# Result rows loaded while the overflow blocks run, and overflow rows merged by indirect transfers

### Which function is being tuned?

```python
T, D = 512, 1024            # tokens, width
N_EXPERTS, TOP_K, D_EXPERT = 32, 2, 256
...
    grp = jnp.argmax(grp_probs, axis=-1)
    p_grp = jnp.take_along_axis(grp_probs, grp[:, None], axis=-1)[:, 0]
...
    top_p, top_e = lax.top_k(jax.nn.softmax(in_grp, axis=-1), TOP_K)
    weights = p_grp[:, None] * top_p / jnp.sum(top_p, axis=-1, keepdims=True)
    expert_id = grp[:, None] * EXPERTS_PER_GROUP + top_e
...
        a = jax.nn.silu(xb @ w_gate[e]) * (xb @ w_up[e])
        return (a @ w_down[e]) * wb[:, None].astype(xb.dtype)
...
        x = x + gate2[:, None, :] * hierarchical_moe(
            h, w_group[l], b_group[l], w_router[l], b_router[l],
            w_expert_gate[l], w_expert_up[l], w_expert_down[l])
    return rms_norm_2(x, final_norm_g)
```

### What was edited?

- A second table y_over takes the scatters of the overflow blocks; y_rows takes those of the main blocks alone.
- The eight loads of y_rows into r12 wait for the scatters of the main blocks only, no longer for those of the overflow blocks.
- After its overflow loop GpSimd issues eight indirect transfers (four tiles, two choices), each over 128 rows of r12; an index beyond the table leaves the row as it is, so that only overflow rows are written over. The sums wait for these transfers.
- Overflow blocks take weight slots that do not lie under r12, and the final gains move to a place of their own under the last weights of slot 0.
- VectorE computes the eight index columns in the router with two more instructions.
- Both tables are filled early, during the first block's feed-forward part, by 16 transfers of 512 KB from x.

```diff
@@ -466,6 +466,7 @@
 
         xn_rows = nc.dram_tensor("xn_rows", (T, D), F32).ap()
         y_rows = nc.dram_tensor("y_rows", (2 * T * 2, D // 2), F32).ap()
+        y_over = nc.dram_tensor("y_over", (2 * T * 2, D // 2), F32).ap()
         xn = raw[:, :].rearrange("p (t n) -> p t n", t=NT)
         tri_r, one_r, Aa = route[:, 0:P], route[:, P:P + 2], route[:, P + 2:2 * P + 2].rearrange("p (t n) -> p t n", t=NT)
         last = len(split_pieces()) % 2
@@ -476,7 +477,7 @@
         yb = AR(13824, D).rearrange("p (u n) -> p u n", u=2)
         tab3 = AR(14848, TAB3_N)
         at = [14848 + TAB3_N]
-        final_g = gu_h[:, 0:D]
+        final_g = AR(8192, D)
 
         def AT(n):
             at[0] += n
@@ -610,8 +613,8 @@
 
         def over_slot(v):
 
-            s = (NE - WS + v) % NSLOT
-            return s, 16 * len(range(s, NE, NSLOT))
+            up, down_ = (4, 5, 2, 1)[v], (4, 5, 2, 6)[v]
+            return up, 16 * len(range(up, NE, NSLOT)), down_, 16 * len(range(down_, NE, NSLOT))
 
         def SPsq(f):
 
@@ -656,6 +659,10 @@
                     expert_dn(0)
                 slot, loaded, _ = raw_slot(p)
                 sp.dma_start(slot, wp[n]).then_inc(loaded, 16)
+                if 40 <= n < 56:
+                    rows, c = (y_rows, y_over)[(n - 40) // 8], n % 8
+                    sp.dma_start(rows[256 * c:256 * c + 256].rearrange("(a b) n -> a (b n)", b=8),
+                                 x[128 * (c % 4):128 * (c % 4) + 128].rearrange("(a b) n -> a (b n)", b=4)).then_inc(S("rows_filled"), 16)
                 if n == 0:
                     sp.dma_start(smw, smw_d).then_inc(S("tables_loaded"), 16)
                 if p == ("om", 0):
@@ -723,23 +730,22 @@
                 for v in range(WS):
                     with sp.If(WS * i + v < blocks):
                         e = sp.value_load(bexp_i[0:1, bass.ds(WS * i + v, 1)], min_val=0, max_val=NE - 1)
-                        s, _ = over_slot(v)
+                        s, _, sd, _ = over_slot(v)
                         sp.wait_ge(S("up_ready"), NE - WS + WS * i + v + 1)
                         sp.dma_start(wgu[s].rearrange("p (o n) -> p o n", o=1),
                                      wexp[bass.ds(e, 1), :, 0:2 * PIECE].rearrange("o p n -> p o n")).then_inc(S(f"gu_loaded{s}"), 16)
                         sp.wait_ge(S("y_ready"), NE - WS + WS * i + v + 1)
-                        sp.dma_start(wdn[s].rearrange("p (o n) -> p o n", o=1),
-                                     wexp[bass.ds(e, 1), :, 2 * PIECE:WE].rearrange("o p n -> p o n")).then_inc(S(f"down_loaded{s}"), 16)
+                        sp.dma_start(wdn[sd].rearrange("p (o n) -> p o n", o=1),
+                                     wexp[bass.ds(e, 1), :, 2 * PIECE:WE].rearrange("o p n -> p o n")).then_inc(S(f"down_loaded{sd}"), 16)
             sp.wait_ge(S("up_ready"), 28)
             sp.dma_start(X[:, :], x_spill).then_inc(S("x_back"), 16)
             sp.wait_ge(S("y_ready"), NE)
             sp.dma_start(final_g, tab3_d[:, TAB3_N:TAB3_N + D]).then_inc(S("tables_loaded"), 16)
             for u in range(2):
                 sp.wait_ge(S(f"y_stored{u}"), 16 * (NE // 2))
-            sp.wait_ge(S("over_stored"), blocks + 1)
             for t in range(NT):
                 for k in range(2):
-                    sp.dma_start(r12[:, t, k, :], y_rows.rearrange("(k t p h) n -> t k p (h n)", k=2, t=NT, p=P)[t, k]).then_inc(S((f"first_picked{t}", f"tile_loaded{t}")[k]), 16)
+                    sp.dma_start(r12[:, t, k, :], y_rows.rearrange("(k t p h) n -> t k p (h n)", k=2, t=NT, p=P)[t, k]).then_inc(S(f"tile_loaded{t}"), 16)
             for t in range(NT):
                 sp.wait_ge(S("out_ready"), t + 1)
                 parts = [slice(0, 512), slice(512, D)] if t == NT - 1 else [slice(0, D)]
@@ -865,12 +871,12 @@
                 pool.indirect_dma_start(xg(v), None, xn_rows, bass.IndirectOffsetOnAxis(ap=index, axis=0),
                                         bounds_check=T - 1, oob_is_err=False).then_inc(S(f"xg_loaded{v}"), 16)
 
-            def scatter(u, index):
-
-                pool.indirect_dma_start(y_rows, bass.IndirectOffsetOnAxis(ap=index, axis=0), yb[:, u, :], None,
+            def scatter(u, index, rows):
+
+                pool.indirect_dma_start(rows, bass.IndirectOffsetOnAxis(ap=index, axis=0), yb[:, u, :], None,
                                         bounds_check=4 * T - 1, oob_is_err=False).then_inc(S(f"y_stored{u}"), 16)
 
-            pool.sem_inc(S("over_stored"), 1)
+            pool.wait_ge(S("rows_filled"), 16 * 16)
             for b in range(AHEAD):
                 gather(b, slot_i[0:BS, b:b + 1])
             for b in range(NE + 3):
@@ -879,7 +885,7 @@
                     gather(b % AHEAD, slot_i[0:BS, b + AHEAD:b + AHEAD + 1])
                 if b >= 3:
                     pool.wait_ge(S("y_copied"), b - 2)
-                    scatter((b - 3) % 2, pair_i[:, b - 3:b - 2])
+                    scatter((b - 3) % 2, pair_i[:, b - 3:b - 2], y_rows)
             pool.wait_ge(S("bexp_ready"), 1)
             blocks = pool.value_load(nblk_i[0:1, :], min_val=0, max_val=OVER)
             with pool.Fori(0, OVER // WS) as i:
@@ -894,9 +900,14 @@
                         gather(v, idxc[0:BS, v:v + 1])
                         pool.wait_ge(S("y_copied"), b + 1)
                         pool.sem_inc(S("gather_turn"), 1)
-                        scatter(v % 2, idxp[:, v:v + 1])
+                        scatter(v % 2, idxp[:, v:v + 1], y_over)
                         pool.wait_ge(S(f"y_stored{v % 2}"), 16 * (NE // 2) + 32 * i + 16 * (v // 2) + 16)
-                        pool.sem_inc(S("over_stored"), 1)
+            for t in range(NT):
+                for k in range(2):
+                    pool.wait_ge(S(f"tile_loaded{t}"), 48)
+                    pool.indirect_dma_start(r12[:, t, k, :], None, y_over.rearrange("(r h) n -> r (h n)", h=2),
+                                            bass.IndirectOffsetOnAxis(ap=over_i[:, 4 * k + t:4 * k + t + 1], axis=0),
+                                            bounds_check=2 * T - 1, oob_is_err=False).then_inc(S(f"merged_rows{t}"), 16)
             for t in range(NT):
                 pool.wait_ge(S("ss_f"), t + 1)
                 if t in TILE_BANKS:
@@ -2094,6 +2105,8 @@
             own(dve.tensor_tensor(w1c, pg, gsum, ALU.mult))
             own(dve.tensor_tensor(w2c, w1c, e2, ALU.mult))
             own(dve.tensor_copy(nblk_i, nblkf))
+            own(dve.tensor_scalar(over_f, slots, float(NE * BS), 8.0 * T, ALU.is_lt, ALU.mult))
+            own(dve.scalar_tensor_tensor(over_i, second, 8.0 * T, over_f, ALU.add, ALU.add))
             dve.wait_ge(S("ended_summed"), 1)
             own(dve.tensor_scalar(bexpf, OB[:, 0:OVER], float(NE - 1), None, ALU.min))
             dve.tensor_copy(bexp_i[:, :], bexpf).then_inc(S("bexp_ready"), 1)
@@ -2168,9 +2181,8 @@
                 ins.then_inc(S("out_ready"), 1)
 
             def summed_here(t):
-                dve.wait_ge(S(f"first_picked{t}"), 16)
+                dve.wait_ge(S(f"merged_rows{t}"), 32)
                 own(dve.scalar_tensor_tensor(Xv[:, t, :], r12[:, t, 0, :], w1c[:, t:t + 1], Xv[:, t, :], ALU.mult, ALU.add))
-                dve.wait_ge(S(f"tile_loaded{t}"), 32)
                 dve.scalar_tensor_tensor(Xv[:, t, :], r12[:, t, 1, :], w2c[:, t:t + 1], Xv[:, t, :], ALU.mult, ALU.add).then_inc(S("x_final"), 1)
 
             summed_here(0)
@@ -2883,20 +2895,19 @@
                         pe.wait_ge(S("act_whole"), b + 1)
                         pe.wait_ge(S("act_copied"), b - 1)
                         act_turned(u, turned_by_matmul)
-                        pe.wait_ge(S(f"down_loaded{s}"), before + 16 * i + 16)
+                        pe.wait_ge(S(f"down_loaded{sd}"), before_down + 16 * i + 16)
                         pe.wait_ge(S("act_copied"), b + 1)
                         pe.wait_ge(S("y_copied"), b - 1)
-                        down(b, u, s)
+                        down(b, u, sd)
             pe.wait_ge(S("x_back"), 32)
             pe.wait_ge(S("diagonals_ready"), 1)
             for t, banks in TILE_BANKS.items():
                 for half in range(2):
                     pe.matmul(banks[half][:, :], ident, Xv[:, t, half * 512:(half + 1) * 512], start=True, stop=False)
             for n, (t, banks) in enumerate(TILE_BANKS.items()):
-                pe.wait_ge(S(f"first_picked{t}"), 16)
+                pe.wait_ge(S(f"merged_rows{t}"), 32)
                 for half in range(2):
                     pe.matmul(banks[half][:, :], weight_diag[:, n, 0, :], r12[:, t, 0, half * 512:(half + 1) * 512], start=False, stop=False)
-                pe.wait_ge(S(f"tile_loaded{t}"), 32)
                 for half in range(2):
                     ins = pe.matmul(banks[half][:, :], weight_diag[:, n, 1, :], r12[:, t, 1, half * 512:(half + 1) * 512], start=False, stop=True)
                 ins.then_inc(S("tile_summed"), 1)
```

(4 more changed lines are left out.)

### What does the profiler show before the change?

How to read it: one execution, slowest core, us unless ns; L and a number is a source line. 1 busy time by engine, 2 the same in 40 slices (tenths; PEclk the granted TensorE clock), 3 DMA queues, 4 the chain that set the end, 5 groups by cost and what they waited for, 6 DMA issues and landing times.

```text
span 1598.0 us, 21257 instructions
## 1 busy us (share of the span) xinstructions
PE 1503.4 (94%) x8338; PEld 1188.7 (74%) x8338; DVE 782.5 (49%) x1490; ACT 454.9 (28%) x734; POOL 588.3 (37%) x486
## 2 busy tenths in 40 slices
PE   7999999999999999999999999999999989977885
PEld 6978887878888888877888988775788766544442
DVE  5475657387786863245605602445313354432334
ACT  4342334342222313252414332442223211100001
POOL 5551222434545444553533154510254313321222
PEclk9999999999999999999999999999999999988898
DMA  4250110335445442222322022310143799999995
GB/s 174 104 199 27 53 54 1 132 132 199 170 179 190 182 161 105 105 113 79 112 79 80 27 83 102 115 54 1 43 169 139 302 354 365 370 397 367 394 409 208
DMA packets 37348, 260.92 MB, mean 163 GB/s; under 512 B 7280, under 2 KB 7920, under 8 KB 13184
## 3 DMA queue, kind: packets, MB, share of 16 engines
q1 hardware_dynamic: 31488, 251.13, 41.4%
q0 software_dynamic: 5760, 8.41, 1.7%
HBM read 252.69 MB, written 17.30 MB: 169 GB/s over the span
## 4 chain that ended last, share of the span: by engine, by line
PE 83%; DVE 6%; issue 5%; ACT 2%; POOL 2%; DMA 1%; DVEq 0%; SPq 0%; ACTq 0%; POOLq 0%
PE G L2214 13%; PE G L2216 12%; PE G L2215 12%; PE SA L2802 4%; PE G L2802 4%; PE SA L2214 3%; PE SA L2216 3%; PE SA L2215 3%; PE PB L2216 3%; PE PB L2215 3%; PE PB L2214 3%; PE OB L2411 2%; POOL wl L770 1%; PE PB L2810 1%; PE SA L2682 1%
## 5 line engine op out<-in xcount | busy, mean ns | idle before, releaser
L770 POOL TENSOR_TENSOR wl<-raw,wh 128x512 fp32r<-128x512 f32 x352 | 476.3, 1385 | 676.0 <-ACT wh L925 666.3
L925 ACT ACTIVATE wh<-raw 128x2048 fp32r<-128x2048 f32 x90 | 172.3, 1914 | 270.9 <-PE SA L2216 142.6
L2214 PE MATMUL G<-Hh,wh 128*128 128x512 f32 x544 | 216.4, 398 | 2.6 <-DVE arena L1617 1.4
L2216 PE MATMUL G<-Hh,wl 128*128 128x512 f32 x544 | 212.8, 391 | 0.0
L2215 PE MATMUL G<-Hl,wh 128*128 128x512 f32 x544 | 212.4, 391 | 0.0
L1694 DVE SCALAR_TENSOR_TENSOR arena<-arena,st 128x256 f32<-128x256 f32 x144 | 132.9, 923 | 5.1
L2214 PEld LDWEIGHTS G<-Hh,wh 128*128 128x128 f32 x544 | 102.5, 188 | 23.4 <-issue 2.2
L2216 PEld LDWEIGHTS G<-Hh,wl 128*128 128x128 f32 x544 | 102.4, 188 | 22.2
L2215 PEld LDWEIGHTS G<-Hl,wh 128*128 128x128 f32 x544 | 102.6, 189 | 19.5
L865 POOL DMA_INDIRECT raw<-xn_rows,arena x38 | 36.6, 963 | 131.2 <-PE G L2818 107.5
L2214 PE MATMUL G<-wh,Hh 128*128 128x256 f32 x256 | 77.6, 303 | 1.1 <-POOL wl L770 1.0
(11 more groups left out here) (535 smaller groups left out, 3087.4 us busy)
## 6 DMA issues: line engine op xcount, KB each, us to landing
raw<-in_pieces_dram SPq DMA_DIRECT2D x91, 1024.0 KB, 4.8
arena<-in_pieces_dram SPq DMA_DIRECT2D x24, 1024.0 KB, 4.8
arena<-in_wexp_dram SPq DMA_DIRECT2D x11, 2048.0 KB
dn_w<-in_wexp_dram SPq DMA_DIRECT2D x18, 1024.0 KB
arena<-in_wexp_dram SPq DMA_DIRECT2D x12, 1024.0 KB, 26.9
gu_y<-in_wexp_dram SPq DMA_DIRECT2D x6, 2048.0 KB
gu_z<-in_wexp_dram SPq DMA_DIRECT2D x5, 2048.0 KB, 43.3
gu_h<-in_wexp_dram SPq DMA_DIRECT2D x4, 2048.0 KB, 37.1
```

The lines of the kernel that those rows point to most:

```text
L770: ins = pool.tensor_tensor(low_[:, part], whole[:, part], high[:, part], ALU.subtract)
L925: act.activation(split_pair(s)[0], wait_raw(act, sp_list[s]), ACT.Copy).then_inc(S("high_split"), 1)
L2214: pe.matmul(out, ah, bh, start=first, stop=False)
L2216: return pe.matmul(out, al, bh, start=False, stop=last)
```

### How long did it take before?

| what | before |
|---|---|
| median time of three runs | 1604.31 us |
| the profiled execution's own time | 1599.82 us |
| its span, first to last instruction | 1598.0 us |
| TensorE busy | 1503.4 us (94%) |
| VectorE busy | 782.5 us (49%) |
| GpSimd busy | 588.3 us (37%) |
| ScalarE busy | 454.9 us (28%) |
| mean granted TensorE clock | 0.981 |
| DMA share of the queue that SyncE feeds | 41.4% |
| DMA share of the queue of GpSimd's indirect transfers | 1.7% |
| bytes moved by DMA | 260.92 MB |

### What was predicted before the run?

The path was taken to end in GpSimd's overflow work: 1574.5 + 4.4 + 1 + 10.4 gives the last issue near 1590.3 us, landing 2 us later against 1586.24; about +6, less 1, predicting 1609.0 us, range 1602.0 to 1614.0.

### Did it help?

Run time went up by 0.6%.

| | before | after |
|---|---|---|
| median time | 1604.87 us (4 runs) | 1616.87 us (4 runs) |
| lowest to highest | 1603.09 to 1606.16 us | 1614.79 to 1618.27 us |
| ratio to before | | 1.006, 95% interval 1.0042 to 1.0079 |
| span of the profiled execution | 1598.0 us | 1613.6 us |
| issue of the last overflow scatter to the end of the span | 25.9 us | 36.7 us |

The kernel became slower, by 12.0 us between the medians. The ratio on record lies a little under the quotient of the two medians (1.0075); its interval is 6.7 to 12.7 us. Two profiled executions can't be laid over each other as they stand: the one of before took 1599.82 us, 5.0 us under the median in the table, and the one of after already runs 2.8 us late at its 300th microsecond, while the first thing that was changed, the filling of the tables, begins at 432 us. The last row of the table is free of that.

A forecast was written before the change was run, and what follows sets the result against it.

The forecast's parts named there:

- the first term: End of the kernel: the 4 MB of result-row loads put about 11.7 us on the path, which the change removes.
- Loads over before the last scatter lands: SyncE's result-row loads, waiting for main blocks alone, start near 1560 to 1562 us and finish before the last overflow scatter lands.
- One microsecond charged for sharing the DMA engines: First overflow scatter, which already held GpSimd for 5.28 us, shares the engines with the early loads: 1 us charged.
- Leaving the loop, charged 4.4 us by VectorE's time for it: GpSimd must leave its overflow loop before the transfers; charged the 4.41 us VectorE needed for the same loop.
- Eight transfers of 1.30 us each on the path: GpSimd's eight indirect transfers after the last overflow scatter start 1.30 us apart, about 10.4 us in all.
- Sums closer together, taken as 1 us won: Weighted sums at the end run closer together, which takes about 1 us off the added time.
- The filling of the tables and the two router steps hidden: Early filling of the tables and VectorE's two small router steps should be hidden, adding no time.

### Why was the prediction right in direction and wrong in size?

The forecast was slower, 1609.0 us with a range up to 1614; the measured 1616.87 us is slower by 12.0 us where 4.7 were forecast.

The main cause of the outcome: the change put a new chain on GpSimd behind the last overflow scatter, and took in exchange nothing off the path. With the eight merging transfers left out and all else kept, the kernel took 1605.40 us against 1605.45 us of the kernel before (ratio 1.0002, 0.9988 to 1.0016). The chain consists of the landing of the scatter under the early loads' traffic (5.85 us), leaving the loop of overflow blocks (5.18 us with the start of the first transfer), and four transfers with their landing (6.93 us); TensorE's first weighted products therefore start 17.96 us after the last scatter's issue instead of 9.41 us.

The step that failed was the first term: "The 4 MB of loads therefore put about 11.7 us on the path." That was read from the distance between the issue of the loads (1574.52 us) and the sum of the last tile (1586.24 us). In the kernel before, VectorE needed 4.41 us to leave its loop while the scatter landed, and was out at 1574.63 us, just after the loads were issued. The loads then ran beside its diagonal weights and TensorE's 5.85 us of identity products. The chain of waits of the kernel before shows VectorE and TensorE and no load, and the first weighted products followed the identity products at once. What the new chain replaced was the 9.41 us from scatter to products, and the loads were not in them. The forecast took off 14.1 us instead (1586.24 - 1572.10), which made it too small by 4.7 us.

The terms of the forecast beside what the traces show, in us from the issue of the last overflow scatter:

| term | forecast | measured |
|---|---|---|
| replaced: from that issue to the weighted sums of the kernel before | -14.1 (last tile) | -9.4 (first products) |
| landing of the scatter, with the charge for sharing | 2.4 + 1 | 5.85 |
| leaving the loop, to the start of the first transfer | 4.4 | 5.18 |
| transfers and the landing of the last that counts | 10.4 + 2 (eight) | 6.93 (four) |
| sums and what follows | -1 | 2.2 |
| together | 5.1 | 10.8 |

Loads over before the last scatter lands: wrong. They were expected from about 1560 us on; they were issued from 1568.35 us on, since the last main block's scatter, issued at 1560.03 us, had to land first and took 8.2 us. They then lay across the last overflow scatter, which landed 5.85 us after its issue, at 1582.74 us; the last load, issued at 1572.9 us, took 13.3 us and landed 3.4 us after it.

One microsecond charged for sharing the DMA engines: right mechanism, wrong place and size. It was charged to the first overflow scatter, which held GpSimd for 5.40 us against 5.28 us. The last scatter paid 3.5 us: with only two of the eight loads made it landed in 2.36 us, and the kernel took 1612.69 us. Holding the loads back until that scatter had landed gave 2.36 us too, but then they slowed the merging transfers (6.4 us for the slowest landing instead of 3.2), and the kernel took 1614.93 us. The Trainium skill, page "DMA: Bandwidth & Descriptors", section "Queues, rings and completion order", says that each DMA engine takes turns between its queues and drains a whole packet from one before it goes to the next. The trace fits that, with 2.36 us alone against 5.85 us under the loads; no run here shows the order of single packets.

Leaving the loop, charged 4.4 us by VectorE's time for it: close. From the landing until the last absent block was skipped it took 4.0 us, and 1.15 us more to the first transfer. With one pass instead of four, 5.18 us became 1.44 us and the kernel took 1612.61 us; with one pass and only two of the eight loads it took 1607.26 us. The Trainium skill, page "Advanced Engine Details and Errata", section "Control Flow Timing", gives a compare-and-branch about 108 ns. The trace has 0.22 us for one skipped block, which holds more than that one instruction.

Eight transfers of 1.30 us each on the path: the pace was nearly right, 10.0 us from the first start to the last, the place was not. The chain goes through the first four alone (3.98 us from the first start to the fourth, 2.95 us to its landing), since tiles 0 and 1 come first and TensorE is busy with tile 1 while the others are issued. This error made the forecast larger by 5.5 us (12.4 charged, 6.93 measured) and hid the failed step in part. That the forecast came as near as it did is owed to this luck.

Sums closer together, taken as 1 us won: wrong, they cost 2.2 us more. After 8.71 us of idle time TensorE's first four products ran at the lower clock and took 3.38 us instead of 1.72; the other 0.6 us are spread behind them.

The filling of the tables and the two router steps hidden: right, within some 2 us, by the kernel without the merge.

### What carries over to other kernels?

Before a transfer is moved off the end, look whether the chain of waits holds it at all: the distance from its issue to its last user is no price when that user also waits for something else for as long. Here 11.7 us so read were worth nothing. Work put behind a loop with a run-time count pays for every iteration that is not there, on the engine that issues it (here 0.22 us for each skipped block), so what has to follow the last real iteration at once should be reachable without the others. And a bulk load moved to run beside a small transfer on which the path waits lengthens that transfer, here by 3.5 us; the gain has to be larger than that.

### What did the runs show of the hardware?

An indirect scatter of 128 rows landed 2.35 to 2.36 us after its issue with the DMA engines nearly idle, and 5.85 to 6.30 us under a 4 MB load (three kernels). An indirect transfer whose rows are mostly skipped is not cheaper to issue: two overflow blocks hold at most 128 of the 1024 indices, yet each of the eight transfers kept GpSimd for 0.99 to 1.80 us, the scatter of a whole block 1.00 us.

The 1.80 us belong to one transfer alone, the fourth, the very one for which the path waits; it landed in 2.90 us, the three before it in 2.1 to 2.2. It started 0.35 us after VectorE had begun its first weighted sum (1591.55 us). With the loads held back that sum began at 1591.32 us, and the slow transfer was the seventh, started at 1591.78 us (1.69 us). In all five kernels with the transfers the slow one starts 0.35 to 0.46 us after that sum begins. The reason is not shown.

After TensorE had stood idle for 8.71 us, its clock was granted at the lower level, 1.2 GHz (PEclk 0.50), and its first four products took 3.38 us; the next four took 1.72 us. Windows of the changed kernel (us; busy and count of PE, PEld, DVE, ACT, POOL; PEclk, DMA share, GB/s):

```profile
1586.00:1588.00 2.00, 0.15 (x1) 0.00 (x0) 0.00 (x0) 0.00 (x0) 0.07 (x1) 1.00 0.02 4
...
1592.00:1594.00 2.00, 0.00 (x0) 0.00 (x0) 1.96 (x2) 0.00 (x0) 1.71 (x1) 0.50 0.03 0
1594.00:1596.00 2.00, 1.15 (x2) 0.63 (x3) 0.16 (x1) 1.15 (x2) 1.69 (x2) 0.50 0.06 1
```

This is the 1.66 us that the changed kernel lost in the products themselves. Where TensorE had waited for 1.18 us only, in the kernel with two early loads and one pass of the loop, its clock was still granted in full (PEclk 1.00) and the same four products took 1.98 us.
